# Gates stage: three modulation tiles made by TensorE instead of VectorE; last expert stage: turns moved ahead of the down product

## The diff under test

In the gates stage the class that makes the modulation tiles is exchanged: `ModTiles`, which the kernel already uses in another stage, in place of `ModSums`. The eight weight slices of a tile are multiplied with the condition vector on TensorE, in four groups of 32 output rows; a copy brings the four partial sums to SBUF, and a second product with a matrix that picks those four rows spreads the sum over all partitions. The bias row is read ahead of the weights, and GpSimd no longer clears the tiles. VectorE does the gate work first and the copies behind it.

In the last layer's expert unit TensorE does both halves of the next unit's row turns and the second half's activation turn ahead of the down product, which before stood between its two halves. ScalarE does both SiLU halves first, then the copy of the first turned half, the copy of the next unit's rows, and the copy of the second half.

```diff
@@ -925,7 +925,7 @@
     raw = st.sb("raw", [P, n, 32])
     b = st.sb("b", [P, 6, n, 16])
     s = st.sem("moves_in small_in sum_in logits raw_there beta expA expB decay chain sums exps")
-    job = ModSums(m, st, *mod, 7, 3)
+    job = ModTiles(m, st, *mod, (5, 6, 7), 3)
     with st.block() as block:
         @block.sync
         def _(sp):
@@ -947,6 +947,8 @@
                     last = nc.tensor.matmul(m.ps[:, 0, t * 32:(t + 1) * 32], hx[:, k, t * P:(t + 1) * P],
                                             ws[:, k, :], start=(k == 0), stop=(k == KD - 1))
             last.then_inc(s.logits, 1)
+            job.product(pe, 0)
+            job.product(pe, 1)
             job.spread(pe, 0)
             pe.wait_ge(s.decay, 1)
             for d in range(2):
@@ -957,8 +959,10 @@
                 last = nc.tensor.matmul(m.ps[:, 3 + d, 0:8 * n].rearrange("p (t h) -> p t h", h=8),
                                         m.ones, g, start=True, stop=True)
             last.then_inc(s.sums, 1)
-            for i in range(1, job.n):
-                job.spread(pe, i)
+            for i in range(2, job.n):
+                job.product(pe, i)
+                job.spread(pe, i - 1)
+            job.spread(pe, job.n - 1)
 
         @block.scalar
         def _(act):
@@ -981,8 +985,7 @@
         @block.vector
         def _(dve):
             link = Linked(dve, s.chain)
-            job.sum(dve, 0)
-            job.sum(dve, 1)
+            job.choose(dve)
             dve.wait_ge(s.logits, 1)
             nc.vector.tensor_copy(raw[:], m.ps[:, 0, 0:n * 32].rearrange("p (t c) -> p t c", c=32)
                                   ).then_inc(s.raw_there, 1)
@@ -1001,6 +1004,8 @@
             nc.vector.scalar_tensor_tensor(out=b[:, 5, :, :], in0=b[:, 4, :, :], scalar=-1.0,
                                            in1=across(al[:], n), op0=ALU.mult, op1=ALU.mult
                                            ).then_inc(s.decay, 1)
+            job.part_on_vector(dve, 0)
+            job.part_on_vector(dve, 1)
             dve.wait_ge(s.sums, 1)
             for d in range(2):
                 hs = slice(8 * d, 8 * d + 8)
@@ -1016,11 +1021,7 @@
             link(nc.vector.scalar_tensor_tensor(out=p.nbege[:], in0=p.beta[:], scalar=-1.0, in1=p.egc[:],
                                                 op0=ALU.mult, op1=ALU.mult))
             for i in range(2, job.n):
-                job.sum(dve, i)
-
-        @block.gpsimd
-        def _(pool):
-            job.clear(pool)
+                job.part_on_vector(dve, i)
     st.close()
 
 
@@ -2255,11 +2256,15 @@
                 gate_and_up(gate, up, 1, 0, KD)
                 turn_a(u, 0)
                 turn_x(u + 1, 0)
+                if G == 2:
+                    turn_x(u + 1, 1)
+                    turn_a(u, 1)
                 weights_there(2)
                 pe.wait_ge(s.y_copied, u + 1)
                 down_product(u, down, 0)
-                turn_a(u, 1)
-                turn_x(u + 1, 1)
+                if G == 1:
+                    turn_a(u, 1)
+                    turn_x(u + 1, 1)
                 after_hi = pe.value_load(r.start[0:1, bass.ds(e + 2, 1)], min_val=0, max_val=r.units)
                 down_product(u, down, 1)
                 return after_hi
@@ -2324,10 +2329,16 @@
 
             def unit(u, b):
                 gate_silu(u, 0)
-                move_a(u, 0)
-                gate_silu(u, 1)
-                move_a(u, 1)
-                move_x(u + 1)
+                if G == 1:
+                    move_a(u, 0)
+                    gate_silu(u, 1)
+                    move_a(u, 1)
+                    move_x(u + 1)
+                else:
+                    gate_silu(u, 1)
+                    move_a(u, 0)
+                    move_x(u + 1)
+                    move_a(u, 1)
                 act.wait_ge(s.y_copied, u + 2)
                 act.sem_inc(s.sending, 1)
                 for h in range(2):
```

## The program it belongs to

```python
def ada_params(cond, w, b):
    m = jax.nn.silu(cond) @ w + b
    return jnp.split(m[..., None, :], N_MOD, axis=-1)
```

```python
def swiglu(t, w_gu, w_dn):
    g, u = jnp.split(t @ w_gu, 2, axis=-1)
    return (jax.nn.silu(g) * u) @ w_dn
...
    def one_block(args):
        rb, e = args
        return swiglu(t_pad[rb], w_gu[e], w_dn[e]).astype(jnp.float32)
```

## Baseline

| what | value |
|---|---|
| median of 3 runs | 4013.98 us (4004.97 to 4023.62) |
| the profiled execution: time, span | 4018.64 us, 4016.6 us |
| TensorE matmul busy | 3283.2 us (82%) |
| VectorE busy | 1448.1 us (36%) |
| ScalarE busy | 782.4 us (19%) |
| GpSimd busy | 729.2 us (18%) |
| gates stage, first instruction to the first of the next stage | 78.6 to 130.6 us |
| granted TensorE clock from 60 to 131 us | 0.52 |
| units in the last expert stage (192 half turns) | 96 |
| granted TensorE clock from 3550 to 3850 us | 1.00 |

### One profiled run, no edit

The page is one execution under the profiler, slowest core; times in us unless marked ns, Lnnn a source line. Parts: engine busy times, 40 slices in busy tenths (PEclk is TensorE's granted clock), DMA queues, the critical chain, the costliest instruction groups (busy, mean ns, idle before and its releaser), DMA issues. The chain is left out here.

```text
span 4016.6 us, 59516 instructions
## 1 busy us (share of the span) xinstructions
PE 3283.2 (82%) x21559; PEld 2026.9 (50%) x21560; DVE 1448.1 (36%) x2776; ACT 782.4 (19%) x1859; POOL 729.2 (18%) x777
## 2 busy tenths in 40 slices
PE   4789988986888868986988857956678889999995
PEld 3459758743544533444554423432444456676662
DVE  2566575664100114334110024166554531111114
ACT  1343343221111111011111111110133112222221
POOL 0014205301111120001111110042100033333324
PEclk6889999997999988997999978978688889999997
DMA  6321021254999984346999983310074269998985
GB/s 279 69 82 41 12 70 63 85 207 153 412 410 412 409 363 178 126 180 237 411 407 417 418 333 142 125 75 1 16 181 100 115 239 367 362 368 318 364 319 199
DMA packets 169623, 910.55 MB, mean 227 GB/s; under 512 B 68800, under 2 KB 71450, under 8 KB 123419
## 3 DMA queue, kind: packets, MB, share of 16 engines
q1 hardware_dynamic: 119324, 782.03, 50.8%
q10 hardware_dynamic: 28548, 76.60, 5.3%
q0 software_dynamic: 21632, 50.37, 3.7%
HBM read 847.35 MB, written 83.59 MB: 232 GB/s over the span
## 5 line engine op out<-in xcount | busy, mean ns | idle before, releaser
L2229 PE MATMUL ps<-moe_spare,moe_xT 128*64 128x128 f32 (+1 forms) x2944 | 528.5, 340 | 0.0
L2366 DVE TENSOR_TENSOR moe_act<-moe_sg,ps 64x128 f32<-64x128 f32 (+1 forms) x328 | 112.9, 344 | 952.6 <-ACT moe_sg L2314 952.6
L2227 PE MATMUL ps<-weight_ring,moe_xT 128*64 128x128 f32 (+1 forms) x2304 | 357.3, 315 | 37.7 <-DMA weight_ring<-in_w_dram 36.8
L2193 POOL COPY moe_xg<-moe_xin 64x1024 f32<-64x1024 f32 x172 | 177.1, 1029 | 1143.0 <-PE ps L2210 853.3
L2229 PEld LDWEIGHTS ps<-moe_spare,moe_xT 128*64 128x64 f32 x2944 | 375.7, 143 | 0.0
L2227 PE MATMUL ps<-moe_spare,moe_xT 128*64 128x128 f32 (+1 forms) x2208 | 342.1, 314 | 40.3 <-issue 40.3
L2229 PE MATMUL ps<-weight_ring,moe_xT 128*64 128x128 f32 (+1 forms) x2304 | 357.8, 315 | 0.0
L2227 PEld LDWEIGHTS ps<-weight_ring,moe_xT 128*64 128x64 f32 x2304 | 281.3, 141 | 142.1 <-issue 55.4
L2227 PEld LDWEIGHTS ps<-moe_spare,moe_xT 128*64 128x64 f32 x2208 | 267.7, 140 | 128.4 <-issue 90.5
L2229 PEld LDWEIGHTS ps<-weight_ring,moe_xT 128*64 128x64 f32 x2304 | 280.3, 141 | 0.0
L2314 ACT ACTIVATE moe_sg<-ps 64x128 f32<-64x128 f32 (+1 forms) x328 | 102.6, 313 | 790.3 <-PE ps L2229 761.8
(11 more groups left out here) (632 smaller groups left out, 5400.1 us busy)
## 6 DMA issues: line engine op xcount, KB each, us to landing
weight_ring<-in_w_dram SPq DMA_DIRECT2D x66, 2048.0 KB, 10.9
moe_spare<-in_w_dram SPq DMA_DIRECT2D x62, 2048.0 KB, 10.6
weight_ring<-in_w_exp_gu_dram SPq DMA_DIRECT2D x32, 2048.0 KB, 10.6
moe_spare<-in_w_exp_gu_dram SPq DMA_DIRECT2D x32, 2048.0 KB, 11.1
moe_y<-in_w_dram SPq DMA_DIRECT2D x22, 2048.0 KB, 10.8
modulation<-in_w_dram SPq DMA_DIRECT2D x22, 2048.0 KB, 10.7
expert_rows<-moe_y ACTq DMA_DIRECT2D x262, 128.0 KB, 8.7
moe_spare<-in_w_exp_dn_dram SPq DMA_DIRECT2D x16, 2048.0 KB, 11.7
```

Source lines behind the costliest of these rows:

```text
L2193: nc.gpsimd.tensor_copy(xg[:], xin[:, b, :]).then_inc(s.x_moved, 1)
L2227: nc.tensor.matmul(m.ps[0:UR, half, 0:W], xT[:, k, :], gate[:, k, cols], start=(k == 0), stop=(k == KD - 1))
L2229: last = nc.tensor.matmul(m.ps[UR:P, half, 0:W], xT[:, k, :], up[:, k, cols], start=(k == 0), stop=(k == KD - 1))
L2366: nc.vector.tensor_tensor(act_[:, cols], sg[UR:P, cols], m.ps[UR:P, half, 0:W], ALU.mult).then_inc(acted[half], 1)
```

## Expected

Both changed stages lie whole on the path, closed by barriers; TensorE paces the expert stage, busy 145.6 of 150 us. Expert stage 25 us plus gates stage 8 us gave 33 us, so 3981 us, range 3950 to 4004.

## Timing with the edit

Faster: a run takes 1.2% less time than it did.

| | before | after |
|---|---|---|
| median, us | 4015.23 (4 runs, 4004.97 to 4023.62) | 3967.69 (4 runs, 3962.67 to 3972.66) |
| ratio, 95% interval | | 0.9883 (0.9854 to 0.9911) |
| span of the profiled execution, us | 4016.6 | 3969.8 |
| gates stage, us | 52.0 | 42.9 |
| stage behind it (first four heads), us | 149.6 | 146.1 |

A stage's length is the distance between the first instructions behind two barriers; the last expert stage is measured between its first and its last copy of a down product. A scan or heads stage here is one of the unchanged stages that follow the gates stage. The kernel is 47.5 us faster by the medians and 46.8 us by the two spans. Of the 46.8 us, the expert stage gives 21.9, the gates stage 9.1, the stage behind it 3.5, the first scan stage 6.1, the second 0.9; the rest is spread in pieces of at most about 2 us.

The account below looks back on a forecast made before the run.

Parts of the forecast that it names:

- The new order shortens a unit by up to 0.45 us: Last expert stage: both down halves run back to back, next unit begins near 3508.9 instead of 3509.40; 43 us for 96 units.
- Transfers take back near half of 43 us and leave 25: Last expert stage: transfers cannot follow the shorter units that far; waits for weights take back near half, leaving 25 us.
- The gates stage gains 8 us: Gates stage: tile products move to TensorE, mostly at half clock; 8 us taken as the gain.
- a choice between 1 and 11: Gates stage: ends about 1 us earlier at half clock, 11 us earlier with the clock rising after the first product.
- The sum is 25 + 8, and nothing behind these two stages changes: Whole kernel: two stages change, each whole on the path to the end; 25 + 8 = 33 us, 3981 us.

## Afterwards

### Why the prediction was right in direction and too small in size

The forecast was 3981 us, 33 us faster, in a range of 3950 to 4004; the kernel took 3967.69 us, 47.5 us faster. Main causes, as the runs show them: the expert stage is about 20 us shorter (with that change alone the kernel took 3990.27 us against 4020.21), and the gates stage and the stage behind it 12.6 us shorter (with the gates change alone it took 3998.64 against 4020.21).

- *The new order shortens a unit by up to 0.45 us.* Right in kind, a little high (and the times it was read from, 3509.40 against 3508.9, make it 0.5): the usual period went from 6.78 to 6.39 us, the median to 6.45, and with half the weight bytes the new order was worth 0.36 us a unit. The second SiLU did come 0.11 us behind the first turn, as forecast, but the second turn came 0.85 us behind it instead of 0.76 and the down product 1.02 instead of 0.86. The gain needs both engines' orders: with TensorE's turns moved and ScalarE's order left as it was, the period rose to 6.89 us, since the second SiLU started 0.55 us after the first turn instead of 0.11 and TensorE stood 0.52 us before the second turn.
- *Transfers take back near half of 43 us and leave 25.* Right in kind, a little high in what is left: 21.9 us of stage in the profiled pair. With each weight transfer cut to half its bytes, the new order gained 34.9 us; with full transfers 19.5 us on the mean of three profiled executions of each order. So about 15 us go to late transfers. They show as waits for down weights (7.9 us before, 15.0 after), as a new wait for stores of finished rows (12.0 us on VectorE, about 5 us of longer periods) and, less, as lower clock behind the waits (a down product of 3.68 us instead of 1.94).
- *The gates stage gains 8 us.* The size was near (52.0 to 42.9 us, 9.1), in part by luck: 8 was a choice between 1 and 11 and not a sum, the clock rose only behind the second product (3.64 and 3.54 us, then 1.92) and not behind the first, and the reason was incomplete. The forecast priced products on TensorE against sums on VectorE and let the clock decide between 1 and 11 us. It also passed over the wait in front of the sums: VectorE stood idle for 24.69 us until 99.45 us, at last for a 6 KB bias row that had been issued behind 6 MB of weights. With that row read first and nothing else changed, the sums started at 90.57 us and the stage took the same 42.9 us. With the whole change and the row put back to last place it took 42.9 us as well: TensorE was busy with the logits until 101 us anyway and began its first product at 101.08. Either way gets there alone; they do not add. On that row the Trainium skill states in "DMA: Bandwidth & Descriptors", section "Queues, rings and completion order", that each DMA engine consumes the descriptors of a ring in order; the trace agrees in so far as the row, issued at 81.56 us behind three transfers of 2 MB, released its reader 17.9 us later.
- *What TensorE did add had no term in the sum.* With the products there, the clock has risen by the end of the stage: the next stage's first sixteen matmul records took 7.10 us, against 8.88 before and 9.68 us with the early bias row and VectorE. That stage took 146.1 us in all three profiled executions with the products and 148.7 to 149.8 in the six without, 3.5 us in the profiled pair of before and after. In the time of the whole kernel this does not stand out: with the early row alone a single execution took 3994.73 us, and the six with the gates change alone 3993.20 to 4004.64.
- *The sum is 25 + 8, and nothing behind these two stages changes.* This is where the forecast fell short. The parts with a shown cause are 21.9 + 9.1 + 3.5 = 34.5 us of the 46.8 in the profiled pair, close to the forecast of 33, in part because errors cancel (the expert stage 3.1 us too high, the gates stage 1.1 too low, 3.5 left out); the other 12.3 us (9.0 of the 21.6 us with the gates change alone) are not settled. The stages behind were faster in the profiled pair (first scan 179.7 to 173.6 us, with a granted clock of 0.95 instead of 0.90). Across nine profiled executions (the kernel before, the one after and seven variants) the first scan took 170.4 to 179.7 us with the sums on VectorE, and 171.7 to 173.6 with the products; the second scan 174.3 to 181.8 and 170.6 to 176.6. The change may shift where the clock falls in them, or three executions may have been lucky: stages that an edit does not touch differ as much, as the expert stage in its old order took 667.3, 661.3 and 660.1 us. With the early bias row alone the first scan took 171.5 us and the second 179.8, so an earlier end of the gates stage does not shorten both.

### What to carry to other kernels

Before an engine's work is moved to another engine, look at what the first waited for: here a small row behind large transfers on one queue cost the stage as much as the move saved (9.1 us), and issuing it first would have been enough. When the order of a unit is changed on one engine, change the engines that feed it too, and count how much of the saving the transfers can follow: 34.9 us of shorter units, as measured with half the weight bytes, came to about 20 with full transfers, which held the DMA engines at a share of 0.91 before the change.

### What the runs showed of the hardware that was not expected

- The bias row's place in the queue decided 8.9 us: VectorE's first sum began at 99.45 us with the row last and at 90.57 us with the row first, with the same three 2 MB transfers beside it.
- During 20.7 us of gate logits (96 records of 128x32) TensorE stayed at the lower clock (0.50 granted): the products behind them took 3.64 and 3.54 us, the third 1.92 us. Over the gates stage the granted clock was 0.61 with the products and 0.50 before and with the early row alone, and it was carried into the next stage, whose first sixteen records took 7.10 us with the products, 8.88 and 9.68 us without.
- Halving the weight bytes left the old order's usual period at 6.78 us and took only the long periods away (11.3 and 13.0 us to at most 7.2): the stage gained 8.8 us on the mean of the old order and 24.2 us on that of the new, so the same transfers cost the faster order 15 us more.
- A late weight cost more than its wait: behind 7.49 us without work the next eight down records took 3.68 us instead of 1.94, at a granted clock of 0.50.
